# Query columns of a hybrid encoder layer projected from tokens that are not yet normalized

## The diff under test

The query columns are projected from tokens without the factor too, straight behind the gate columns. The spread of the factors moves from between the gate columns' fifth and sixth block to behind the query columns' first block. The query columns get their factor from two new VectorE multiplications, from PSUM into `cqT`; the squares and the last multiplication of the query columns read `cqT` in SBUF instead of PSUM. The eight normalizations of `uT` now wait for the query columns' matmul of the same block; four of them stand behind the gate columns, four behind the gates' rows. `u_meta` moves behind the scans. Pair 0 waits for all eight.

```diff
@@ -270,7 +270,7 @@
     u_meta = view(at_sb, 3 * D, KT, 32)
     KA = 280
     pe_misc = sem("pe_misc")
-    CKV_DONE, SCALE_DONE, CQ_DONE, SUM_KV_DONE, KR_DONE, SUM_Q_DONE, GATES_TURNED = range(1, 8)
+    CKV_DONE, IF_DONE, SCALE_DONE, SUM_KV_DONE, KR_DONE, SUM_Q_DONE, GATES_TURNED = range(1, 8)
     SCALED = KT
     DIAGS = SCALED + MT + 1
     SCALE_COPIED, ROOT_KV, ROOT_Q = 1, 2, 3
@@ -897,9 +897,9 @@
         act.dma_start(m_dram[:, :], nm_nat[0:64, META:TK]).then_inc(m_stored, 16)
         act.wait_ge(pe_misc, SUM_KV_DONE)
         nc.scalar.activation(in_two(root[:, 0:TK]), halves(2), ACT.Sqrt, scale=1.0 / KVL, bias=eps_col).then_inc(root_ready, 1)
-        act.wait_ge(pe_misc, CQ_DONE)
+        act.wait_ge(low_used, 2)
         for n in range(2):
-            nc.scalar.activation(junk[:, TK + n * T:TK + (n + 1) * T], bank(6 + n), ACT.Square).then_inc(sq_ready, 1)
+            nc.scalar.activation(junk[:, TK + n * T:TK + (n + 1) * T], cqT[:, n, :], ACT.Square).then_inc(sq_ready, 1)
         act.wait_ge(pe_misc, SUM_Q_DONE)
         nc.scalar.activation(root[:, TK:TK + T], bank(3), ACT.Sqrt, scale=1.0 / QL, bias=eps_col).then_inc(root_ready, 1)
         act.wait_ge(pe_misc, KR_DONE)
@@ -1126,19 +1126,14 @@
 
         dve.wait_ge(root_ready, SCALE_COPIED)
         dve.wait_ge(ut_ready, SCALED)
-        for k in range(3):
-            normalize(k)
         dve.wait_ge(pe_misc, CKV_DONE)
         nc.vector.tensor_tensor(in_two(ckv_raw), halves(4), in_two(rstd_rep), ALU.mult).then_inc(low_used, 1)
-        dve.wait_ge(pe_ut, KT)
+        dve.wait_ge(pe_misc, IF_DONE)
         st.alone(nc.vector.tensor_tensor(in_two(zif), halves(0), in_two(rstd_rep), ALU.mult))
         st.alone(nc.vector.tensor_scalar(zif, zif, gate_bias, None, ALU.add))
         nc.vector.scalar_tensor_tensor(g_tmp[64:128, :], zif[64:128, :], -1.0, zif[64:128, :], ALU.mult, ALU.min).then_inc(exp_in, 1)
-        for k in range(3, KT):
+        for k in range(4):
             normalize(k)
-        dve.wait_ge(ut_ready, DIAGS + KT)
-        st.did(nc.vector.tensor_copy(u_meta[:, :, 0:META], uT[:, :, T:TK]))
-        st.did(nc.vector.memset(u_meta[:, :, META:32], 0.0))
 
         dve.wait_ge(rope_in, 32)
         for n in range(2):
@@ -1152,10 +1147,20 @@
             st.did(nc.vector.tensor_copy(row[0:H, META:TK], src[p0:p0 + H, 0:T]))
             st.did(nc.vector.tensor_copy(row[32:32 + H, 0:T], src[p0 + 32:p0 + 32 + H, 0:T][:, ::-1]))
         st.settle()
+        for k in range(4, KT):
+            normalize(k)
         st.alone(nc.vector.tensor_tensor_scan(b_row[0:64, :], lf_row[0:64, :], zero_row[0:64, :], 0.0, ALU.add, ALU.add))
         st.alone(nc.vector.tensor_tensor(a_row[0:64, :], li_row[0:64, :], b_row[0:64, :], ALU.subtract))
         st.alone(nc.vector.tensor_tensor_scan(top_row[0:64, :], a_row[0:64, :], a_row[0:64, :], 0.0, ALU.max, ALU.max))
         nc.vector.tensor_tensor(g_tmp[0:64, :], b_row[0:64, :], top_row[0:64, :], ALU.add).then_inc(exp_in, 1)
+        dve.wait_ge(pe_ut, KT)
+        for n in range(2):
+            st.did(nc.vector.tensor_tensor(cqT[:, n, :], bank(6 + n), rstd_rep[:, 0:T], ALU.mult))
+        st.settle()
+        dve.sem_inc(low_used, 1)
+        dve.wait_ge(ut_ready, DIAGS + KT)
+        st.did(nc.vector.tensor_copy(u_meta[:, :, 0:META], uT[:, :, T:TK]))
+        st.did(nc.vector.memset(u_meta[:, :, META:32], 0.0))
         st.alone(nc.vector.tensor_scalar(top_row[0:64, :], top_row[0:64, :], -1.0, None, ALU.mult))
         def natural(nat, row):
 
@@ -1188,7 +1193,7 @@
         dve.wait_ge(root_ready, ROOT_Q)
         st.alone(nc.vector.reciprocal(root[:, TK:TK + T], root[:, TK:TK + T]))
         for n in range(2):
-            st.did(nc.vector.scalar_tensor_tensor(cqT[:, n, :], bank(6 + n), g_q[:, n:n + 1], root[:, TK:TK + T], ALU.mult, ALU.mult))
+            st.did(nc.vector.scalar_tensor_tensor(cqT[:, n, :], cqT[:, n, :], g_q[:, n:n + 1], root[:, TK:TK + T], ALU.mult, ALU.mult))
         st.settle()
         dve.sem_inc(low_used, 1)
         base = st.end()
@@ -1638,21 +1643,20 @@
         last.then_inc(pe_misc, 1)
         pe.wait_ge(if_in, 16)
         for k in range(KT):
-            if k == 5:
+            for n in range(2):
+                last = nc.tensor.matmul(PS[:, n, 0:HALF], w_if[:, k], uT[:, k, n * HALF:(n + 1) * HALF], start=k == 0, stop=k == KT - 1)
+        last.then_inc(pe_misc, 1)
+        pe.wait_ge(cq_in, 16)
+        for k in range(KT):
+            if k == 1:
                 pe.wait_ge(const_in, 16)
                 pe.wait_ge(ut_ready, DIAGS)
                 for m in range(MT):
                     nc.tensor.matmul(PS[:, 2, m * P:(m + 1) * P], ones, diag[:, m, :], start=True, stop=True)
                 nc.tensor.matmul(PS[:, 3, 0:META], ones[0:META, :], diag[0:META, MT, 0:META], start=True, stop=True).then_inc(pe_misc, 1)
             for n in range(2):
-                last = nc.tensor.matmul(PS[:, n, 0:HALF], w_if[:, k], uT[:, k, n * HALF:(n + 1) * HALF], start=k == 0, stop=k == KT - 1)
+                last = nc.tensor.matmul(bank(6 + n), w_cq[:, k, n * P:(n + 1) * P], uT[:, k, 0:T], start=k == 0, stop=k == KT - 1)
             last.then_inc(pe_ut, 1)
-        pe.wait_ge(cq_in, 16)
-        for k in range(KT):
-            pe.wait_ge(ut_ready, DIAGS + k + 1)
-            for n in range(2):
-                last = nc.tensor.matmul(bank(6 + n), w_cq[:, k, n * P:(n + 1) * P], uT[:, k, 0:T], start=k == 0, stop=k == KT - 1)
-        last.then_inc(pe_misc, 1)
         pe.wait_ge(sq_ready, 1)
         pe.wait_ge(root_ready, SCALE_COPIED)
         for n in range(2):
@@ -1710,6 +1714,7 @@
                 with_u(bank(0), wq_s).then_inc(pe_q, 1)
             else:
                 pe.wait_ge(kr_ready, 2)
+                pe.wait_ge(ut_ready, DIAGS + KT)
                 up_to(bank(0), wq_s, 0, T, range(4))
                 turn_rope()
                 sum_cq()
@@ -1723,7 +1728,7 @@
                 turn_gates()
             pe.wait_ge(ml_w[1], i * 16 + 16)
             if not before:
-                pe.wait_ge(low_used, 2)
+                pe.wait_ge(low_used, 3)
             for m in range(MT):
                 group(pe, PS[:, 3 + m // 2, (m % 2) * 256:(m % 2 + 1) * 256], [(uT[:, k, m * P:(m + 1) * P], wv_s[:, k, :]) for k in range(KT)])
             pe.wait_ge(k_ready, i + 1)
```

## The computation

```python
u = rms_norm(h, norm_mix[l])
z = u @ w_in[l]
m_q, m_k, m_v, m_o, m_i, m_f, a_cq, a_ckv, a_kr, gate_pre = jnp.split(z, list(IN_OFFSETS), axis=-1)

def rms_norm(x, g):
    xf = x.astype(jnp.float32)
    y = xf * lax.rsqrt(jnp.mean(xf * xf, axis=-1, keepdims=True) + EPS)
    return (y * g.astype(jnp.float32)).astype(x.dtype)

# mlstm_branch: i_pre, f_pre become the gates; cumulative sums and maxima of them over the tokens
# mla_branch: q from rms_norm(cq, g_q), k and v from rms_norm(ckv, g_kv), rope(k_rope, pos)
```

## Baseline

| | us |
|---|---|
| median of 3 runs | 1759.94 |
| lowest and highest | 1757.25, 1761.4 |
| the profiled execution | 1757.5 |
| its span in the trace | 1755.8 |

### Profiler output for the unedited kernel

The page is one execution under the profiler, slowest core; times in us unless marked ns, Lnnn a source line. Parts: engine busy times, 40 slices in busy tenths (PEclk is TensorE's granted clock), DMA queues, the critical chain, the costliest instruction groups (busy, mean ns, idle before and its releaser), DMA issues.

```text
span 1755.8 us, 32380 instructions
## 1 busy us (share of the span) xinstructions
PE 1647.9 (94%) x13849; PEld 779.9 (44%) x13849; DVE 605.7 (34%) x1059; ACT 218.8 (12%) x468; POOL 261.1 (15%) x330
## 2 busy tenths in 40 slices
PE   7999999999999999899989897999989998999976
PEld 5676676554554445433433333333333332433324
DVE  5465446554451013561312213132222221312225
ACT  2321221221220001100000000000000000000001
POOL 1010011000005001312121212112112121121101
PEclk9999999999999999899999999999999998999999
DMA  7331433111115224599999999999999999999997
GB/s 254 123 120 51 129 110 72 47 39 51 36 36 164 81 75 189 177 380 411 426 421 427 422 421 426 396 429 423 425 400 422 429 422 397 423 418 430 422 428 288
DMA packets 94747, 493.41 MB, mean 281 GB/s; under 512 B 11232, under 2 KB 62672, under 8 KB 76784
## 3 DMA queue, kind: packets, MB, share of 16 engines
q1 hardware_dynamic: 81936, 460.58, 65.0%
q0 software_dynamic: 12272, 30.52, 4.9%
q10 hardware_dynamic: 416, 0.43, 0.1%
HBM read 472.97 MB, written 23.76 MB: 283 GB/s over the span
## 4 chain that ended last, share of the span: by engine, by line
PE 73%; DMA 24%; issue 2%; DVE 1%; SPq 0%; ACT 0%; POOL 0%; POOLq 0%; ACTq 0%; DVEq 0%
PE PS L1969 26%; DMA ring<-in_w 21%; PE PS L479 21%; PE PS L1981 7%; PE PS L1790 6%; PE PS L1878 3%; PE PS L1752 2%; PE PS L1833 2%; DMA ring<-y_dram 1%; PE PS L1702 1%; PE PS L1837 1%; PE PS L1823 1%; PE PS L1654 1%; DMA x_sb<-in_x 1%; PE PS L2054 0%
## 5 line engine op out<-in xcount | busy, mean ns | idle before, releaser
L1969 PE MATMUL PS<-ring,mix_sb 128*32 128x512 f32 x5376 | 614.4, 616 | 55.3 <-DMA ring<-in_w 54.3
L1969 PEld LDWEIGHTS PS<-ring,mix_sb 128*32 128x32 f32 x5376 | 174.6, 113 | 477.3 <-issue 397.6
L1981 PE MATMUL PS<-ring,hm_sb 128*32 128x256 f32 x5376 | 296.5, 379 | 1.3 <-DMA ring<-in_w 1.2
L1536 DVE TENSOR_TENSOR low_sb<-PS,low_sb 128x1536 f32<-128x1536 f32 (+1 forms) x32 | 49.9, 1558 | 604.3 <-PE PS L1969 604.3
L1981 PEld LDWEIGHTS PS<-ring,hm_sb 128*32 128x32 f32 x5376 | 172.3, 110 | 132.9 <-issue 19.0
L479 PE MATMUL PS<-uT_sb,ring 128*128 128x512 f32 (+2 forms) x368 | 134.6, 522 | 0.0
L1031 ACT ACTIVATE hm_sb<-hm_sb 128x768 f32<-128x768 f32 (+1 forms) x32 | 24.5, 766 | 706.4 <-DVE hm_sb L1538 706.4
L829 POOL COPY ints<-ints 128x3 int32 (+1 forms) x30 | 5.6, 186 | 674.8 <-ACT hm_sb L1037 674.8
L479 PEld LDWEIGHTS PS<-uT_sb,ring 128*128 128x128 f32 x368 | 69.3, 190 | 63.3 <-issue 59.3
L774 POOL DMA_INDIRECT mix_sb<-xt_dram,ints x84 | 86.3, 1027 | 63.0 <-POOL ints L816 23.9
L800 POOL DMA_INDIRECT y_dram<-hm_sb,ints x80 | 80.7, 1009 | 43.4 <-POOL ints L829 24.5
(11 more groups left out here) (317 smaller groups left out, 1299.8 us busy)
## 6 DMA issues: line engine op xcount, KB each, us to landing
ring<-in_w SPq DMA_DIRECT2D x58, 4096.0 KB, 20.0
ring<-in_w SPq DMA_DIRECT2D x72, 2048.0 KB, 21.1
ring<-in_w_in SPq DMA_DIRECT2D x24, 512.0 KB, 4.1
ring<-in_w_in SPq DMA_DIRECT2D x8, 1024.0 KB, 5.4
y_dram<-at_sb POOLq DMA_DIRECT2D x4, 2048.0 KB, 10.5
ring<-in_w SPq DMA_DIRECT2D x8, 1024.0 KB, 5.6
ring<-y_dram SPq DMA_DIRECT2D x4, 2048.0 KB, 23.3
ring<-m_dram POOLq DMA_DIRECT2D x16, 256.0 KB, 4.9
```

The source lines that it names most:

```text
L1536: V.tensor_tensor(hid, PS[:, at:at + g, :], b1_row.unsqueeze(1).broadcast_to([P, g, 2 * QR]), ALU.add).then_inc(hid_used, 1)
L1969: last = nc.tensor.matmul(PS[32 * j:32 * j + 32, at + t, :].rearrange("p (c n) -> p c n", c=2), xgT[n][:, k, 32 * t:32 * t + 32], w1_c[k][ ...
L1981: last = nc.tensor.matmul(PS[32 * j:32 * j + 32, Y_BANK + t, 0:QR], actT[:, k, 32 * t:32 * t + 32], w2_in[k // 2][:, k % 2, j * QR:(j + 1) ...
```

## Forecast, written ahead of the run

TensorE was taken to bound the kernel, with ScalarE's square root arriving 0.5 us earlier at `turn_rope`. The wait's 1.65 plus the clock's 1.6 gave +3.25 us; on the median 1759.94, 1763.2 us, range 1759.5 to 1766.8.

## Measured

The edit hardly moved the run time (+0.27%).

The changed kernel takes 1762.67 us in the median of 11 runs (1760.28 to 1764.28); the kernel before, on the same chip, 1757.69 (1755.12 to 1761.4, 11 runs). The ratio is 1.0027 with a 95% interval of 1.0019 to 1.0034, which is 4.7 us (3.3 to 6.0) slower. The forecast was +3.25 us; the sign and the mechanism were right, one term, the clock's, was about half of what the profiled execution shows.

The account below looks back on a forecast made before the run.

Parts of the forecast that it names:

- TensorE shorter by 4.5 us: On TensorE up to `turn_rope`: it would stand ready at 42.5 us instead of starting at 47.01.
- VectorE longer by 2.0 us: On VectorE up to `gates_ready`: `natural` 2.0 us later, delaying ScalarE's square root and starting `turn_rope` at 48.65, +1.65 us.
- The clock: TensorE, idle 6.1 us before `turn_rope`, would then run at half clock: +1.6 us, bounds 0 and 3.2.
- Nothing gives it back: After `turn_rope`, nothing later was found that waits for a fixed hour; the rest was put at nothing.
- Hold: Rival, TensorE's halt before `turn_rope`: the clock does not fall or later work absorbs it; +1.65 us, 1761.6; chance 0.10.
- Early root: Rival, at `turn_rope`: ScalarE's square root is already done, so the 4.5 us saving stands; 1755.4 us; chance 0.07.
- second halt: Rival: the query-square sum finds its squares not ready, or half clock lasts 6 us; another 3 us, 1766.2; chance 0.08.

Follow-up runs that it names:

- halt filled: The changed kernel with six further matmuls that nothing reads, placed before `turn_rope`; ratio 1.0014 against the kernel before, +2.5 us (0.9 to 4.0).
- hole of before filled: The kernel before with three further matmuls that nothing reads, ahead of the spread; ratio 0.9991 against the kernel before, -1.6 us (-3.2 to 0).
- spread alone: The kernel before with only the spread moved behind all eight gate columns; ratio 0.9999 against the kernel before, -0.2 us (-1.6 to 1.4).

## Review

### Why the prediction was right, and where it was off

**TensorE shorter by 4.5 us: right.** Query columns done at 38.08 (forecast 38.2), half of q by 42.6 (42.5), the wait for the normalized blocks of no weight.

**VectorE longer by 2.0 us: right.** Last normalization behind the last query matmul (38.10), `natural` at 44.42 (44.4), store at 45.83 (45.95), root at 48.41 (48.5), `turn_rope` at 48.54 (48.65): +1.53 where +1.65 was forecast.

**The clock: the term that was mis-sized.** I took 1.6 us, the loss behind the hole of before, as the price of any fall, and gave 3.2 as the upper bound. Measured were 3.3 and 2.2 behind the halt of 5.92 us and 2.9 behind the one of 4.28. The half clock itself lasted 6.8 us in these three executions, twice the 3.4 us behind the hole of before; 6.2, 4.0 and 5.4 us of it lay behind the halt, and about half of that is lost. The forecast had both thoughts ("half clock twice as long", "where in it the work resumes is chance"), but as the reason for its bound and not for its middle; the first execution passes the bound by 0.1. With 3.3 in its place the forecast's sum is 4.95, against 4.84 in the trace and 4.7 in the runs.

**The median: near by luck.** 1763.2 was forecast and 1762.67 measured, but two errors cancel there. The forecast stood on 1759.94, the median of the three runs of before known then; eleven runs give 1757.69, 2.25 us less. The change was forecast 1.4 us too small. On 1757.69 the same sum gives 1760.9.

**Nothing gives it back: right** as far as the experts, from the v columns to them 670.9 and 671.3 us; what the experts' stretch adds stays open.

**The rivals.** "Hold" did not come: the clock fell in all three profiled executions with a halt of 4.28 or 5.92 us. "Early root" had the right price and the right condition, and needed another edit to come true. Of "second halt" one half did not come: the squares were done under `turn_rope`, as forecast. The other half did: half clock for 6 us (6.2 behind the halt of the first execution). But it was priced wrongly, at 3 us more than the forecast; it cost 3.3 us in place of 1.6, 1.7 more, which is the same event as the forecast's own upper bound and not a rival to it. The sum put the time just inside 0.2%, with 0.47 on that side against 0.46 on slower; it came out beyond, at 0.27%, and the 11 runs tell a change from none more finely than the 3.5 us assumed (1.3 us to either side).

### What to carry to other kernels

Before an engine's queue is shortened, look for the next semaphore it meets and ask when that is given: here 4.5 us of TensorE's time ran into a square root whose own chain had 0.5 us of slack, and the change made that chain longer. The halts of 2.8 us and more had a second price here beside their length, the clock behind them, and those up to 1.64 us had none; filling a halt with matmuls that nothing reads is a cheap way to measure that price apart. Where the whole varies by more than the effect, read the effect at the first line behind the stage, and check that the way from there is unchanged.

### What the runs showed of the hardware

Read in stretches of 0.25 us, the granted clock was at 0.50 for 3.4 us in all three executions with the hole of 2.81 to 3.12 us ahead of the spread (from 24.1 to 27.5 in the kernel before), and for 6.8 us in all three with a halt of 4.28 or 5.92 us ahead of `turn_rope`, although TensorE worked without a pause from the end of the halt on. Behind the hole the clock fell only 0.8 to 1.2 us after TensorE had resumed. In the longer halts it fell while TensorE still stood: 5.3 and 3.0 us after the beginning of the 5.92 us in the two executions, 2.8 us after that of the 4.28 us. So 6.2, 4.0 and 5.4 us of half clock were left for the matmuls, and the 12 records lost 3.3, 2.2 and 2.9 us: the longer halt did not always cost more. Halts of 0.77 to 1.64 us left the clock at 1.00 (halt filled, hole of before filled, spread alone).
